# Gate products of a mixture-of-experts block: fp32 matmuls replaced by pairs of rounded-fp32 matmuls

**Trace summary.** One profiled execution on the slowest core, in us unless ns is written; L12 is line 12 of the kernel. 1 busy time (PEld: TensorE's weight loads), 2 busy tenths in 40 slices (PEclk: granted clock), 3 DMA queues, 4 the chain that ended last, 5 costly groups with the idle time before them and its releaser, 6 DMA issues.

```text
span 1418.0 us, 23510 instructions
## 1 busy us (share of the span) xinstructions
PE 1369.5 (97%) x8449; PEld 1263.7 (89%) x8449; DVE 1206.6 (85%) x2619; ACT 708.7 (50%) x1314; POOL 762.4 (54%) x466
## 2 busy tenths in 40 slices
PE   6999789999999999999999999999999999999999
PEld 2464556778999999999999999999999999999999
DVE  4767887666989899988998976599999999999996
ACT  1245774234435885388736863343433443343342
POOL 0000000302688787888787878766765665666450
PEclk9999999999999999999999999999999999999999
DMA  9830101454689999999999999999999999999995
GB/s 354 313 117 0 61 1 60 163 214 180 211 289 328 332 339 355 411 366 340 333 406 375 330 357 385 412 369 400 401 394 399 394 400 402 397 401 394 399 400 195
DMA packets 158229, 438.81 MB, mean 309 GB/s; under 512 B 16608, under 2 KB 50720, under 8 KB 156832
## 3 DMA queue, kind: packets, MB, share of 16 engines
q1 hardware_dynamic: 91632, 244.55, 47.1%
q0 software_dynamic: 46080, 167.79, 30.6%
q10 hardware_dynamic: 20400, 24.95, 4.9%
HBM read 390.02 MB, written 47.22 MB: 308 GB/s over the span
## 4 chain that ended last, share of the span: by engine, by line
PE 79%; DVE 8%; DMA 5%; POOL 4%; ACT 2%; issue 2%; SPq 0%; ACTq 0%; DVEq 0%; POOLq 0%
PE ps L1305 11%; PE ps L1306 11%; PE ps L1304 11%; PE ps L1253 8%; PE ps L1255 8%; PE ps L1254 8%; PE ps L1264 6%; PE ps L992 3%; DMA qkT<-in_w_ada 3%; POOL lo L574 2%; DMA rows<-in_u_rows,E 1%; PE ps L1161 1%; PE ps L1164 1%; PE ps L1150 1%; PE ps L1152 1%
## 5 line engine op out<-in xcount | busy, mean ns | idle before, releaser
L837 ACT ACTIVATE hi<-raw 128x1024 fp32r<-128x1024 f32 x256 | 271.0, 1059 | 268.3 <-PE ps L1306 137.1
L574 POOL TENSOR_TENSOR lo<-raw,hi 128x1024 fp32r<-128x1024 f32 x123 | 296.2, 2410 | 143.1 <-ACT hi L837 142.4
L1253 PE MATMUL ps<-h2hi,hi 128*128 128x352 f32 x1024 | 335.0, 327 | 4.7 <-POOL lo L574 3.7
L1255 PE MATMUL ps<-h2hi,lo 128*128 128x352 f32 x1024 | 330.4, 323 | 0.0
L1254 PE MATMUL ps<-h2lo,hi 128*128 128x352 f32 x1024 | 330.3, 323 | 0.0
L1304 PE MATMUL ps<-chi,hi 128*128 128x352 f32 x1008 | 324.1, 322 | 0.0
L1305 PE MATMUL ps<-clo,hi 128*128 128x352 f32 x1008 | 324.1, 322 | 0.0
L1306 PE MATMUL ps<-chi,lo 128*128 128x352 f32 x1008 | 324.1, 322 | 0.0
L587 POOL DMA_INDIRECT row_res<-in_v_tiles,E x91 | 166.5, 1830 | 107.3 <-DVE y_tok L1784 70.7
L1253 PEld LDWEIGHTS ps<-h2hi,hi 128*128 128x128 f32 x1024 | 193.0, 189 | 6.3 <-POOL lo L574 4.9
L1254 PEld LDWEIGHTS ps<-h2lo,hi 128*128 128x128 f32 x1024 | 192.6, 188 | 0.0
(11 more groups left out here) (300 smaller groups left out, 2144.1 us busy)
## 6 DMA issues: line engine op xcount, KB each, us to landing
raw<-in_u_tiles SPq DMA_DIRECT2D x128, 512.0 KB, 6.1
raw<-in_v_tiles SPq DMA_DIRECT2D x128, 512.0 KB, 7.4
gelus<-act_out ACTq DMA_DIRECT2D x128, 176.0 KB, 5.7
act_in<-gelus SPq DMA_DIRECT2D x128, 176.0 KB, 9.0
gates<-stage SPq DMA_DIRECT2D x32, 512.0 KB, 8.0
gate<-gates SPq DMA_DIRECT2D x32, 512.0 KB, 9.0
late<-in_w_ada SPq DMA_DIRECT2D x4, 2048.0 KB, 8.2
qkT<-in_w_ada SPq DMA_DIRECT2D x3, 2048.0 KB, 20.5
```

Source lines behind the costliest of these rows:

```text
L574: nc.gpsimd.tensor_tensor(lo[m % 3][:], raw[m % 3][:], hi[m % 3][:].bitcast(F32), ALU.subtract).then_inc(u_lo, 1)
L837: nc.scalar.activation(hi[m % 3][:], raw[m % 3][:], ACT.Copy).then_inc(t_hi, 1)
L1253: nc.tensor.matmul(out, hi[n % 3][:, cols], dense(h2hi, k), start=(k == 0), stop=False)
L1255: last = nc.tensor.matmul(out, lo[n % 3][:, cols], dense(h2hi, k), start=False, stop=(k == KD - 1))
```

**Starting point.**

- median of 3 runs: 1423.63 us (1417.94 to 1425.1)
- profiled execution: 1419.81 us, span 1418.0 us
- granted TensorE clock: 0.994
- PE (TensorE matmul) busy: 1369.5 us, 97%
- DVE (VectorE) busy: 1206.6 us, 85%
- ACT (ScalarE) busy: 708.7 us, 50%
- POOL (GpSimd) busy: 762.4 us, 54%
- line 1264 (gate matmuls) in the chain that ended last: 6%

**Task.**

```python
def peer_ffn(h, w_query, sub_keys, u_table, v_table):      # T = 512 tokens, D = 1024
    q = (xt @ w_query).reshape(T, PEER_HEADS, 2, PEER_KEY_DIM // 2)
    s = jnp.einsum('thpd,hpnd->thpn', q, sub_keys)
    s_top, i_top = lax.top_k(s, K)                          # K = 16
    cand = (s_top[:, :, 0, :, None] + s_top[:, :, 1, None, :]).reshape(T, PEER_HEADS, K * K)
    best, bi = lax.top_k(cand, K)
    e = i_top[:, :, 0][bi // K] * 128 + i_top[:, :, 1][bi % K]
    g = jax.nn.softmax(best, axis=-1)
...
    a = gelu(einsum('tkd,td->tk', u_table[e], x))
    y = einsum('tk,tkd->td', g * a, v_table[e])
```

**Patch.** The right-hand matrix of the gate product held, for each slot, its weight at the column of its expert's first index. It is now the sum of two matrices in rounded fp32. VectorE writes the first: for each token one operation compares the row of column numbers with the index (`iS`) and multiplies by the weight rounded to fp32r (`wH`). ScalarE writes the second by scaling the first by the ratio of the remainder to the rounded weight (`wS`, made ahead of each build by five more small VectorE operations). TensorE adds up two fp32r matmuls in place of one fp32 matmul. The other one-hot, `ohJ`, is stored as fp32r and is written as before.

```diff
-        ohJ, at_t = region(at_t, [(f"ohJ{b}", [P, HB, P], F32) for b in range(2)])
-        ohW, at_t = region(at_t, [(f"ohW{b}", [P, HB, P], F32) for b in range(2)])
+        ohJ, at_t = region(at_t, [(f"ohJ{b}", [P, HB, P], F32R) for b in range(2)])
+        ohW, at_t = region(at_t, [(f"ohW{b}", [P, HB, P], F32R) for b in range(2)])
+        ohL, at_t = region(at_t, [(f"ohL{b}", [P, HB, P], F32R) for b in range(2)])
...
-                    last = nc.scalar.activation(ohW[half][:, t, :], eqI[:, half, t, :], ACT.Copy, scale=wS[:, col:col + 1])
+                    last = nc.scalar.activation(ohL[half][:, t, :], ohW[half][:, t, :].bitcast(F32), ACT.Copy, scale=wS[:, col:col + 1])
...
-                    last = nc.tensor.matmul(ps[:, 2 + half, t * P:(t + 1) * P], ohJ[half][:, t, :], ohW[half][:, t, :],
-                                            start=True, stop=True)
+                    out = ps[:, 2 + half, t * P:(t + 1) * P]
+                    nc.tensor.matmul(out, ohJ[half][:, t, :], ohW[half][:, t, :], start=True, stop=False)
+                    last = nc.tensor.matmul(out, ohJ[half][:, t, :], ohL[half][:, t, :], start=False, stop=True)
...
-                tt_(eqI[:, half, :, :], each, ps[:, 6, col:col + HB].unsqueeze(2).to_broadcast([P, HB, P]), ALU.is_equal)\
-                    .then_inc(eq_ready, 1)
+                for t in range(HB):
+                    last = nc.vector.tensor_scalar(ohW[half][:, t, :], iota[:], iS[:, col + t:col + t + 1],
+                                                   wH[:, col + t:col + t + 1].bitcast(F32), ALU.is_equal, ALU.mult)
+                last.then_inc(eq_ready, 1)
...
-                nc.vector.tensor_copy(wS[:], ps[:, 6, 2 * P:3 * P]).then_inc(w_ready, 1)
+                nc.vector.tensor_copy(iS[:], ps[:, 6, 0:P])
+                settled(nc.vector.tensor_copy(wH[:], ps[:, 6, 2 * P:3 * P]))
+                settled(nc.vector.tensor_scalar(wS[:], wH[:].bitcast(F32), TINY, None, ALU.max))
+                settled(nc.vector.reciprocal(wS[:], wS[:]))
+                settled(tt_(low_weight, ps[:, 6, 2 * P:3 * P], wH[:].bitcast(F32), ALU.subtract))
+                tt_(wS[:], low_weight, wS[:], ALU.mult).then_inc(w_ready, 1)
```

More of the change, by code:

```diff
@@ L49 @@
 MASKED = 1e33
+TINY = 2.0 ** -126
 PW = 260
@@ L153, in build @@
         (eq,), at_q = region(at_t, [("eq", [P, 2, PH, KTOP, KTOP], F32)])
-        (cand, eqI), at_t = region(at_t, [("cand", [P, PH, NC], F32), ("eqI", [P, 2, HB, P], F32)])
-        ohJ, at_t = region(at_t, [(f"ohJ{b}", [P, HB, P], F32) for b in range(2)])
-        ohW, at_t = region(at_t, [(f"ohW{b}", [P, HB, P], F32) for b in range(2)])
+        (cand,), at_t = region(at_t, [("cand", [P, PH, NC], F32)])
+        ohJ, at_t = region(at_t, [(f"ohJ{b}", [P, HB, P], F32R) for b in range(2)])
+        ohW, at_t = region(at_t, [(f"ohW{b}", [P, HB, P], F32R) for b in range(2)])
+        ohL, at_t = region(at_t, [(f"ohL{b}", [P, HB, P], F32R) for b in range(2)])
         assert at_q <= at_t
-        (wS, E, Ef, E2, wg, aa, cc, spread), at_t = region(at_t, [
-            ("wS", [P, P], F32), ("E", [P, SLOTS], U32), ("Ef", [P, SLOTS], F32), ("E2", [P, SU - SLOTS], U32),
+        (wS, wH, iS, E, Ef, E2, wg, aa, cc, spread), at_t = region(at_t, [
+            ("wS", [P, P], F32), ("wH", [P, P], F32R), ("iS", [P, P], F32), ("E", [P, SLOTS], U32), ("Ef", [P, SLOTS], F32), ("E2", [P, SU - SLOTS], U32),
             ("wg", [P, SU], F32), ("aa", [P, SU], F32), ("cc", [P, SU], F32), ("spread", [P, XT], F32)])
@@ L1719, in _ @@
             nc.vector.tensor_reduce(spread[:], ident[:].rearrange("p (t r) -> p t r", r=XR), X, ALU.add).then_inc(spread_ready, 1)
+            low_weight = cand[:, 0, 0:P]
             g = 0
```

**Effect.** Slower: a run takes 7.3% more time than it did.

The changed kernel takes 1526.4 us (median; 1523.8 to 1532.2) beside 1422.1 us before: 1.073 times as long, 95% interval 1.070 to 1.076. The profiled execution has a span of 1522.0 us, and TensorE's mean granted clock is 0.964.

The account below looks back on a forecast made before the run. TensorE paced the build steps before, and VectorE was to limit them at about 5.4 us after; 1423.6 less 2 us of remaining idle and 2 us in the last build gave about 1419 us, range 1402 to 1437.

Parts of the forecast that it names:

- VectorE would become the limit: In the 44 build steps VectorE, close behind TensorE, was to set the pace at about 5.4 us a step.
- The failed step: In the builds, four VectorE compare-and-multiply operations at 0.20 us replace one compare of 0.60 us: 17.6 us over 44 steps.
- the 0.80 us that I had put in: Four new VectorE operations of 128 columns in a build step, in place of 0.60 us for one compare.
- The five small operations ahead of each build: Extra VectorE work ahead of the three builds, about 1.5 us each time, 4.5 us in all.
- VectorE's old idle of 24.4 us: VectorE's waits for TensorE's buffer over all builds before; 2 us were to be left after the added work.
- the upper bound: TensorE's gates in a build step: 0.11 us per rounded product of 128 columns, so at most 1.78 us a step.
- The other side I had named: TensorE's gates in builds: rounded 128-column products at the fp32 rate add 78 us, giving 1500 us; slower had 0.27.

**Why the prediction was wrong.**

The forecast was 1419 us, a gain too small to matter; the kernel took 1526.4 us. That VectorE would become the limit was right. What it costs there was not.

**The main cause is a wait of VectorE for GpSimd.** The gate table is built in 44 steps. In each, GpSimd subtracts the rounded part of a 128 x 1024 tile, which takes 2.41 us. VectorE's new compare-and-multiply operations have one tensor input and their output, both in SBUF. One of them that is due during the subtraction isn't through until the subtraction is over: it took 2.30 us in place of 0.34 us and ended 0.10 us behind it. That is a wait of 1.96 us in a typical step. Over the program the 352 operations took 84 us more than at their median time. Small operations ahead of the builds waited too, about 8 us more. With the subtraction cut to 32 of its 1024 columns and VectorE's program untouched the kernel took 1437.5 us, with 512 columns 1475.1 us, with all 1526.4 us. So the waits cost about 89 of the 104 us. With only the column numbers moved to PSUM no such operation took over 0.424 us, though the subtraction ran beside them. The kernel before compared with an index in PSUM, and its one-hots never waited for GpSimd. The Trainium skill, page "SBUF — State Buffer", section "Who interferes with whom", states this: an operation such as `tensor_scalar`, when it runs in a mode with two SBUF ports, takes the port pair that VectorE shares with GpSimd; whichever of the two engines issues first holds the pair for its whole instruction, and the other is blocked. The runs here agree where GpSimd came first; none shows the opposite order, and no trace names the mode.

**The failed step** is the price of the new operation: 0.20 us each, taken from "The nearest row has such a multiplication at 285 ns", with no term in the sum for a wait for GpSimd. That row lies at 143 to 228 us, where GpSimd does nothing. In the builds the operation's mean duration was 0.57 us, against 0.34 us undisturbed. The trace of the kernel before had the answer. VectorE's conversion of 128 x 256 indices, SBUF to SBUF, took 2.14 us beside a subtraction, and 0.29 us without one (timelines of VectorE and GpSimd, before):

```profile
566.94 2.14 DVE L1665 CAST sixf<-six 128x256 f32<-128x256 uint32 x1
```

```profile
566.52 2.41 POOL L574 TENSOR_TENSOR lo<-raw,hi 128x1024 fp32r<-128x1024 f32 x1 [0.89 <-ACT hi L837]
```

The subtraction ends at 568.93 us, the conversion at 569.08 us. A new operation has to be priced by rows from the stretch where it will run, and by rows that read and write the same memories.

**Not every operation in SBUF waits.** The same trace shows it, and it limits the rule. A sum of 4096 columns down to 256 (`tensor_reduce`), from SBUF to SBUF, started inside a subtraction and took 4.42 us, as it did each of its four times. VectorE's subtraction of two tensors that both lie in SBUF did wait, though its output went to PSUM: 2.50 us in place of 0.29 us.

```profile
753.29 4.42 DVE L1691 TENSOR_REDUCE IJW<-eq 128x256 f32<-128x4096 f32 x1
435.67 2.50 DVE L1682 TENSOR_TENSOR ps<-qr,bia 128x128 f32<-128x128 f32 x1
```

```profile
753.06 2.42 POOL L574 TENSOR_TENSOR lo<-raw,hi 128x1024 fp32r<-128x1024 f32 x1 [0.28 <-ACT hi L837]
435.55 2.46 POOL L574 TENSOR_TENSOR lo<-raw,hi 128x1024 fp32r<-128x1024 f32 x1
```

**Undisturbed, the operations are dearer too.** Four take 1.03 us and not the 0.80 us that I had put in, against 0.60 us for the one compare before: 0.86 us a step, 38 us in 44 steps. The five small operations ahead of each build, put in at 4.5 us for all three builds, took 6.2 us where the subtraction was short and 14.2 us in the changed kernel; one of them took 4.53 us, beside two subtractions in a row. VectorE's old idle of 24.4 us pays for part: 38 + 6.2 - 24.4 = 20 us. With the subtraction short, which takes the waits away, the kernel was 14.7 us slower than before. The 5 us between the two I haven't traced.

**TensorE gained nothing.** I had put a step's gates at 1.0 to 1.78 us, and it was the upper bound: a rounded product of 128 columns comes every 0.11 us, 16 in 1.78 us, as long as the eight fp32 products took. With the pairs put into the kernel before, and the one-hots stored rounded for them, the ratio was 1.000 (0.998 to 1.003). With the second of each pair on 64 columns a pair still took 0.22 us, and the weight loads stayed 0.11 us apart. That points to the weight load as the limit, though no run changed the load. The Trainium skill, page "TensorE: Matmul & The Clock Gate", section "LDWEIGHTS (loading the stationary operand)", gives a load as its columns divided by 1.2, in ns; an estimate from it is 107 ns for 128 columns, and the 0.11 us of these traces agree. So even without the wait there was no time to win on TensorE: each fp32 product had left two weight loads in the trace, and each pair leaves two, 704 in all before and after.

**The other side I had named**, a rounded product as slow as the fp32 one (1500 us), came nearer to the measured time by luck; its mechanism was wrong. The pairs cost nothing. With the new one-hots alone, in plain fp32 and with one fp32 product, the kernel took 1523.8 us.

**The granted clock** fell in the builds, to 0.93 of full speed on average at 500 to 550 us, where TensorE sat idle a fifth of the time. It isn't the cause: VectorE had no idle there, and the kernel with the new one-hots alone had a higher mean clock (0.982 against 0.964) and took about as long (1523.8 against 1526.4 us).

**What to carry to other kernels.**

Before giving VectorE a `tensor_scalar` or a conversion from SBUF to SBUF, or an operation on two tensors that are both in SBUF, look at what GpSimd runs in the same stretch. A `tensor_scalar` with its input in PSUM, though slower by itself (0.32 against 0.26 us here), was not held up. Look in the trace of the kernel before for operations whose mean is far above that of their shape elsewhere: they name such a wait ahead of time. And for narrow products count the weight loads: exchanging one fp32 product for two rounded ones kept their number here, and the time too.

**What was new about the hardware.**

- VectorE's `tensor_scalar` from SBUF to SBUF, issued while a GpSimd `tensor_tensor` runs, ends only behind it: waits of 1.96 and 0.86 us with subtractions of 2.41 and 1.30 us that had begun 0.2 us before. With the input in PSUM it isn't held up (at most 0.424 us). In the trace the wait is part of the operation's own duration and not idle time.
- A `tensor_tensor` of VectorE with both inputs in SBUF and its output in PSUM was held up as well (2.50 against 0.29 us); a `tensor_reduce` from SBUF to SBUF was not (4.42 us each of four times).
- That `tensor_scalar` on 128 x 128 with two scalars from memory comes every 0.26 us from SBUF and every 0.32 us from PSUM.
- A rounded-fp32 product of 128 x 128 weights takes 0.11 us for 128 columns, and a pair of 128 and 64 columns takes 0.22 us, as a pair of 128 does; one of 352 columns takes 0.16 us.
